# A load of 16 bytes per row of the first token tile, ahead of ScalarE's other work

## The edit

ScalarE's first instruction is now a load of the first four float32 (16 bytes) of each of the 128 rows of `xT[0]` into `fin`. The load of `gains` stands behind it on the same engine. No instruction reads what was loaded. A wait for it stands ahead of the first instruction that writes `fin`, at the end of the kernel.

```diff
-                            ("gate", TT), ("val", 2), ("down", 4), ("xo", 1), ("fg", 1), ("y", 2)):
+                            ("gate", TT), ("val", 2), ("down", 4), ("xo", 1), ("touch", 1), ("fg", 1), ("y", 2)):
...
+            act.dma_start(fin[:, 0:4], io["xT"][0][:, 0:4]).then_inc(dma["touch"][0], 16)
             act.dma_start(gains[:], io["gains"]).then_inc(dma["gains"][0], 16)
             act.wait_ge(s["ones_set"], 1)
             warm_up(ACT.Sqrt)
...
             inner_high(NG - 1)
 
+            act.wait_ge(dma["touch"][0], 16)
             act.wait_ge(s["y_ready"], 1)
```

## The computation

```python
def reference(x, norm1_g, w_in, ...):          # x (1, 1024, 1024) float32
    ...
    h = rmsnorm(x, norm1_g[l])
    proj = h @ w_in[l]
    c_a, c_g, p_in, q, k, v = jnp.split(proj, split_at, axis=-1)
    ...
    x = x + mix @ w_out[l]
    h2 = rmsnorm(x, norm2_g[l])
    val, gate = jnp.split(h2 @ ffn_up[l], 2, axis=-1)
    gate = jax.nn.gelu(causal_dwconv(gate, ffn_dw_w[l], ffn_dw_b[l]), approximate=False)
    x = x + (val * gate) @ ffn_down[l]
    ...
    return rmsnorm(x, final_g)
```

## Where the time went without the edit

| | before |
|---|---|
| median of 3 runs | 271.64 us (270.4, 271.64, 271.84) |
| profiled execution, its own time | 270.75 us |
| its span, slowest core (3) | 268.6 us |
| spans of cores 0 to 7 | 267.9, 265.9, 266.4, 268.6, 267.7, 266.7, 265.7, 267.5 us |
| PE busy | 260.4 us (97% of the span) |
| DVE, ACT busy | 184.5 us (69%), 141.1 us (53%) |
| share of the chain that ended last | PE 95%, DMA 3%, ACT 1% |
| `DMA x_raw<-in_xT` in that chain | 3% |

### One profiled run, no edit

One profiled execution on the slowest core, in us unless ns is written; L12 is line 12 of the kernel. 1 busy time (PEld: TensorE's weight loads), 2 busy tenths in 40 slices (PEclk: granted clock), 3 DMA queues, 4 the chain that ended last, 5 costly groups with the idle time before them and its releaser, 6 DMA issues.

```text
span 268.6 us, 4201 instructions; the slowest of 8 cores (265.7 to 268.6 us)
## 1 busy us (share of the span) xinstructions
PE 260.4 (97%) x1654; PEld 227.3 (85%) x1654; DVE 184.5 (69%) x318; ACT 141.1 (53%) x224; POOL 30.7 (11%) x46
## 2 busy tenths in 40 slices
PE   8799999999999999999999999999999999999991
PEld 8688888899977777868889999889889988999980
DVE  1674534696899999985200459498786996878863
ACT  3764385726016566738620653491764357545733
POOL 1102410448080000030000030000000000000000
PEclk9999999999999999999999999999999999999998
DMA  5999999969401424208999479918999999993002
GB/s 102 319 238 271 305 338 307 332 194 329 130 13 68 156 78 156 60 21 259 294 343 344 172 234 341 307 62 247 319 329 309 328 328 346 316 320 134 2 0 78
DMA packets 19043, 59.29 MB, mean 221 GB/s; under 512 B 2000, under 2 KB 4432, under 8 KB 18384
## 3 DMA queue, kind: packets, MB, share of 16 engines
q1 hardware_dynamic: 18736, 58.75, 68.3%
q10 hardware_dynamic: 288, 0.27, 0.3%
HBM read 58.49 MB, written 0.52 MB: 220 GB/s over the span
## 4 chain that ended last, share of the span: by engine, by line
PE 95%; DMA 3%; ACT 1%; issue 0%; DVE 0%; SPq 0%; DVEq 0%; ACTq 0%
PE psum L571 39%; PE psum L577 16%; PE psum L809 15%; PE psum L641 7%; PE psum L778 6%; PE psum L699 3%; PE psum L738 3%; DMA x_raw<-in_xT 3%; PE psum L673 2%; PE psum L838 1%; PE psum L685 1%; PE psum L720 0%; PE psum L609 0%; PE psum L676 0%; PE psum L874 0%
## 5 line engine op out<-in xcount | busy, mean ns | idle before, releaser
L1297 DVE TENSOR_TENSOR val_lo<-val_raw,val_hi 128x1024 fp32r<-128x1024 f32 (+1 forms) x24 | 26.0, 1131 | 25.7 <-ACT val_hi L1062 25.7
L809 PE MATMUL psum<-x1g,gate_w 128*128 128x130 f32 x352 | 41.3, 275 | 0.0
L809 PEld LDWEIGHTS psum<-x1g,gate_w 128*128 128x128 f32 x352 | 40.6, 191 | 0.4
L571 PE MATMUL psum<-w_hi,x_hi 128*128 128x512 f32 x64 | 26.1, 408 | 0.0
L577 PE MATMUL psum<-x_hi,w_hi 128*128 128x512 f32 x64 | 24.6, 391 | 1.4 <-ACT x_hi L913 1.4
L571 PE MATMUL psum<-w_hi,x_lo 128*128 128x512 f32 x64 | 25.0, 391 | 0.0
L571 PE MATMUL psum<-w_lo,x_hi 128*128 128x512 f32 x64 | 25.0, 390 | 0.0
L577 PE MATMUL psum<-x_lo,w_hi 128*128 128x512 f32 x64 | 24.9, 389 | 0.0
L577 PE MATMUL psum<-x_hi,w_lo 128*128 128x512 f32 x64 | 24.9, 389 | 0.0
L1062 ACT ACTIVATE val_hi<-val_raw 128x1024 fp32r<-128x1024 f32 (+1 forms) x24 | 21.6, 976 | 0.0
L1271 DVE TENSOR_TENSOR_SCAN keep<-keep 128x1024 f32<-128x1024 f32 (+1 forms) x9 | 20.3, 2254 | 0.2 <-ACT keep L970 0.2
(11 more groups left out here) (176 smaller groups left out, 509.7 us busy)
## 6 DMA issues: line engine op xcount, KB each, us to landing
gate_w<-in_gate_w SPq DMA_DIRECT2D x22, 512.0 KB, 10.6
val_raw<-in_val_w SPq DMA_DIRECT2D x5, 2048.0 KB, 14.4
own_w<-in_own_w SPq DMA_DIRECT2D x10, 512.0 KB, 14.3
down_raw_a<-in_down_w SPq DMA_DIRECT2D x10, 512.0 KB, 6.2
down_raw_b<-in_down_w SPq DMA_DIRECT2D x10, 512.0 KB, 7.7
x_raw<-in_xT SPq DMA_DIRECT2D x16, 256.0 KB, 8.4
wk_raw<-in_wk SPq DMA_DIRECT2D x8, 256.0 KB, 8.5
xn_a<-in_xn SPq DMA_DIRECT2D x4, 512.0 KB, 8.1
```

Source lines behind the costliest of these rows:

```text
L571: ins = mm(dst, lhs[a], rhs[b], start=(first and n == 0), stop=(last and n == 2), **check)
L809: ins = mm(bank[4 + m % 2][:, i * 256:i * 256 + EXT], gate_w[:, (f + i) % TT, k, :], x1g[:, k, :], start=(k == 0 and i == 0), stop=(k == K ...
L1297: tt(val_lo[:, k, 0:n], val_raw[:, g % 2, k, 0:n], val_hi[:, k, 0:n].bitcast(F32), ALU.subtract).then_inc(s["val_low"], 1)
```

## On the chip

Slower: a run takes 1.4% more time than it did.

The changed kernel took 274.54 us (median of 6 runs, 273.3 to 275.21), the kernel before 271.72 us on the same chip (median of 6). The ratio is 1.0136, 95% interval 1.0104 to 1.0169: the change costs 1.4% by the ratio, some 3.7 us, and 2.8 us by the two medians. The profiled execution of the changed kernel took 273.3 us, with a span of 271.2 us; before it was 270.75 and 268.6 us.

The account below looks back on a forecast made before the run. TensorE, busy 97% of the span, was taken to bound the kernel. Gains of 1.5 us, 0.4 us or nothing, weighed 0.35, 0.35 and 0.3, gave some 0.7 us: 270.9 us, range 269.6 to 272.2 us.

Parts of the forecast that it names:

- a hope of up to 1.5 us: Best case at the kernel's start: 1.9 us from late cores level with early ones, less 0.4 us for later gains; weight 0.35.
- TensorE bounds the kernel, and only the start can move: TensorE is busy for 97% of the span, so the change can act only on when its first product begins.
- first-access cost of the tile: Inferred cause of slow first-tile packets; the small load pays it 0.44 us before the tile's issue, saving late cores up to 2.98 us.
- The gains are issued 0.41 us later, which costs 0.4 us: At the start, early cores begin on the gains' landing, so their later issue takes 0.4 us off the 1.9 us gain.
- The strongest way to a slower kernel: Small load meets slow packets, holds gains until near 8.0 us; weights' rounding (0.63 us) precedes the tile's: 272.3 us; slower chance 0.10.
- no work is added to TensorE: The change adds no work to TensorE, the engine taken to bound the kernel; no size was given.

## Review

### Why the prediction was wrong

The forecast was 270.9 us, somewhat faster, on a hope of up to 1.5 us; measured were 274.54 us, 1.4% slower.

The main cause: the small load takes the first place in ScalarE's queue, and the gains, which the first rounding of the weights needs, become its second load. Issued first, the gains took 3.2 to 3.8 us from issue to landing on all 8 cores; behind the small load they took 5.3 to 7.3 us and landed 0.2 or 0.3 us after the first token tile on every core. With the order of the two loads swapped the gains took 3.0 to 3.5 us again and the ratio to the kernel before fell from 1.0136 to 1.0041 (0.9997 to 1.0085); with the load cut to a single row, or reading other memory, it stayed at 1.0114 and 1.011. The damage then goes through two steps. TensorE's first product starts later. And, while it waits or soon after it has begun, some cores lose half their clock for a few us: by the mean clock 22 of 48 core executions, among them the slowest core of all 6, which sets the time, against 7 of 144 in later runs of the kernel before. On the chip of those later runs the kernels with the single row and with the other memory had 14 and 15 of 32.

Point by point:

- **TensorE bounds the kernel, and only the start can move.** Right: span minus the start of the first product was 259.7 to 259.9 us on every core with full clock, before and after (259.8 to 260.2 us in a second profile of the kernel before).
- **The small load may pay a first-access cost of the tile and bring it forward.** This step fell. The small load landed after 2.8 to 3.5 us and did nothing for the tile, which took 5.1 to 7.1 us afterwards; before it took 3.7 to 6.8 us. Over all profiles none of 40 cores with a second load on ScalarE's queue had the tile within 4.0 us, 9 of 24 without it had. The inference rested on one profile in which cores 0, 3, 4 and 7 were late. On one and the same chip each of the 8 cores of the kernel before spanned at most 266.3 us in some execution and at least 268.1 us in another, so lateness was no fixed property of a core or its memory.
- **The gains are issued 0.41 us later, which costs 0.4 us.** This term was mis-sized, and it sets off the rest. Issued 0.43 us later, the gains landed at 6.5 to 8.5 us instead of 3.9 to 4.5 us. A time from issue to landing was taken for a constant of the load; it depended on what stood before it and beside it in the queues. On the slowest core's path it is worth 0.75 us, beside 0.26 us of a later tile: from the tile's landing to the first product there were 0.8 us before (rounding of the tile alone, 0.73 us) and 1.5 us after (rounding of the weights, 0.63 us, ahead of it).
- **The strongest way to a slower kernel: the gains are held until the tile lands, 272.3 us.** The mechanism was right in its end: the gains landed at 8.4 us on the slowest core, and the rounding of the weights (0.63 us) then stood on the path. It was not right in its cause: the small load was not slow, as it landed at 3.9 us, 4.5 us ahead of the gains. Its size lacked two terms, the later tile and the clock, and it had been given a chance of 0.10.
- **Nothing was said of the clock, since no work is added to TensorE.** This term was missing. In the profiled execution the slowest core started at 9.81 us against 8.82 us (1.0 us), and its clock, halved from 10.5 to 13.5 us, cost 1.6 us more; together the 2.6 us between the spans. In size this was the largest single term. The pair that shows it: with 22 warm-up products in place of 14 in the changed kernel, core 1 began its first product at 9.91 us with a clock of 1.00 and spanned 269.8 us, where it had spanned 271.2 us from a start at 9.81 us. Over all executions with 22 warm-up products, those whose slowest core kept its clock took 272.1 us and the others 273.9 us.

Of the two levels of the clock, 1.2 and 2.4 GHz, a granted 0.50 is the lower: the slowest core of the kernel with the one-row load had it from 9 to 12 us, and had run no product from 6.4 to 10.1 us. The Trainium skill, page "TensorE: Matmul & The Clock Gate", section "Part 1: The HAM clock gate (the "warmup" mystery)", says that the throttled state is the default and activity releases it; the traces agree, as the kernel with more warm-up products lost clock on 8 of 80 core executions and, on the same chip and with 14 of them, the kernels with the single row and the other memory on 29 of 64.

Why the second load lands with the tile is not shown. It did in all 40 profiled cores, within 0.0 to 0.6 us. ScalarE's first load, issued at the same moment as SyncE's first weight tile, landed 0.1 or 0.2 us after that tile on 47 of 48 cores. The gains as the only load, issued 0.41 us after the weight tile and just before the token tile, landed between the two on all 8. The Trainium skill, page "DMA: Bandwidth & Descriptors", section "Queues, rings and completion order", states that the queues of SyncE and ScalarE run on the same 16 DMA engines, and that a load's completion signal lands only after every earlier write of the same DMA engine, across its queues. That would tie a small load to a large one beside it, and the traces fit where the two are issued at the same moment; no run here took it apart. Also open is why the tile itself comes later when ScalarE issues two loads. Moving the small load to a third queue was not tried.

### What to carry to other kernels

Ask of every early load which engine's first instruction waits for it, and keep that load first in its queue: a load that nothing reads is not free if it takes that place. Do not carry a landing time over to a load that is issued later or behind another one. Look also at what another queue issues at the same moment: here the small loads landed with the large one beside them. Where TensorE is 97% busy and the time is that of the slowest of 8 cores, a late start can count twice, by its own length and by the clock that some core may lose; one profile of such a kernel does not tell which cores are late.

### What the runs showed of the hardware

- A single 16-byte row, issued ahead on the same queue, was enough to move the 8 KB of gains from 3.2 to 4.0 us after their issue (two profiles of the kernel before) to 4.9 to 7.5 us. Issued at 1.15 us as ScalarE's only load, not at 1.27 to 1.32 us behind the row, they took 2.9 to 5.4 us.
- The same first tile of 256 KB landed between 3.7 and 7.7 us after its issue, in one and the same program between 3.7 and 6.8 us.
- Idle time alone does not tell who loses clock. Core 2 of the changed kernel sat idle for 3.29 us before its first product at 9.22 us and kept 1.00; core 1 sat idle for 2.55 us, began at 1.00, and had 0.50 from 10.5 to 13.5 us. What set the difference was not found.
